# Hybrid block with routed experts on one core: bias row and expert shift moved to other engines, first residual tile by identity products, last expert's loads in quarters

### What is the reference?

```python
mod_x = (jax.nn.silu(c) @ w_mod[l] + b_mod[l])[:, None, :]
x_sh1, x_sc1, x_g1, x_sh2, x_sc2, x_g2 = jnp.split(mod_x, N_MOD, axis=-1)
hx = modulate(rmsnorm(x, g_mix[l]), x_sh1, x_sc1)       # h * (1 + scale) + shift
ux = hx @ w_in[l]
...                                                     # two state-space scans, pooling mixer
x = x + x_g1 * (jnp.concatenate([pool_x, ssm_x], axis=-1) @ w_out[l])
hx2 = modulate(rmsnorm(x, g_ffn[l]), x_sh2, x_sc2)
eidx, gate = route(hx2, w_router, b_router)             # top 2 of 32 experts
# each expert, for the tokens routed to it:
#   y = (silu(xb @ w_gate[e]) * (xb @ w_up[e])) @ w_down[e]
x = x + x_g2 * moe(hx2, eidx, gate, w_gate[l], w_up[l], w_down[l])
return rmsnorm(x, g_final)
```

### What does the change do?

Five edits: the bias row of the second third of the modulation is loaded later and added by VectorE (behind its state scan) where a bias product on TensorE and a copy on ScalarE stood; the experts' shift is no longer broadcast and added to the token rows, but added by ScalarE as it copies each gathered block; the gate row alone is broadcast, and its load stands behind the first load of the last third; the first token tile's residual enters PSUM by products with the identity; the last expert's second half of gate and up weights is loaded in quarters, and the scatter that stood behind its products stands ahead of them.

```diff
@@ SyncE
-            sp.dma_start(modrow[0:97:32], b_mod_rows.rearrange("j (r n) -> j r n", r=3)).then_inc(S("bmod_in"), 16)
...
             sp.dma_start(BC, ssm_bc).then_inc(S("bc_in"), 16)
+            sp.wait_ge(S("consts_set"), 3)
+            sp.dma_start(modrow[0:97:32], b_mod_rows.rearrange("j (r n) -> j r n", r=3)).then_inc(S("bmod_in"), 16)
...
             sp.wait_ge(S("pool_mm"), 1)
             last_third(3, 0)
-            sp.wait_ge(S("mod1_row"), 16)
-            sp.dma_start(ra[:, 6144:8192], row_dram[0:1].broadcast_to([P, 2048])).then_inc(S("g1_in"), 16)
-            sp.dma_start(sh2c, row_dram[0, D:2 * D].rearrange("(p k) -> p k", k=KD)).then_inc(S("sh2c_in"), 16)
             sp.wait_ge(S("pool_mm"), 2)
             gu_load(sp, 0, 0, 0, "up")
             for j in range(4):
                 sp.wait_ge(S("mod2_used"), 2 * j + 2)
                 last_third(j, 1)
+                if j == 0:
+                    sp.wait_ge(S("mod1_row"), 16)
+                    sp.dma_start(g1b, row_dram[0:1, 0:D].broadcast_to([P, D])).then_inc(S("g1_in"), 16)
+                    sp.dma_start(sh2c, row_dram[0, D:2 * D].rearrange("(p k) -> p k", k=KD)).then_inc(S("sh2c_in"), 16)
...
-            sp.wait_ge(S("outs_started"), NT)
+            sp.wait_ge(S("outs_started"), 1)
+            sp.wait_ge(S("outs_act"), 1)
...
+        def gu_quarters(eng, b, e):
+            for c, done in ((4, f"gu_in{b}1"), (6, "gu_early")):
+                at = slice(F * c, F * c + 2 * F)
+                for dst, src in ((Wg, w_gate), (Wu, w_up)):
+                    eng.dma_start(dst[b].rearrange("p k f -> p (k f)")[:, at],
+                                  src[0, e].rearrange("(p k) f -> p (k f)", k=KD)[:, at]).then_inc(S(done), 16)
...
+                        if last and b == 1 and half == 1:
+                            gu_quarters(sp, b, (4 * i + 2 + b) % NE)
...
@@ TensorE
-                if k == 0:
+                if k == 0 and r == 0:
                     pe.wait_ge(S("bmod_in"), 16)
...
-                                   start=False, stop=(k == KD - 1))
+                                   start=(r == 1 and k == 0), stop=(k == KD - 1))
...
             gate_product().then_inc(S("gate_mm"), 1)
+            for n in range(2):
+                mm = pe.matmul(ps[:, n, :], ident, x2[:, n // 2, 512 * (n % 2):512 * (n % 2) + 512], start=True, stop=False,
+                               skip_group_check=True)
+            mm.then_inc(S("outs_started"), 1)
...
+                    if last and k == 6:
+                        pe.wait_ge(S("gu_early"), 64)
...
-                gate_up(i, 3)
+                if last:
+                    scatter(1)
+                gate_up(i, 3, last=last)
                 turn_hidden(i, 2)
                 turn_hidden(i, 3)
-                if not first:
+                if not (first or last):
                     scatter(1)
@@ ScalarE
             act.copy(pT, ps[:, 2:4, :].rearrange("p a (g t) -> p (a g) t", g=2)).then_inc(S("pT_copy"), 1)
-            mod_rows(1, 6)
             act.wait_ge(S("modrow"), 2)
             act.dma_start(row_dram[0].rearrange("(j n) -> j n", j=4), modrow[0:97:32, 1, :]).then_inc(S("mod1_row"), 16)
             act.wait_ge(S("pool_mm"), 1)
...
-            for t in range(NT):
-                act.copy(ps[:, 2 * t:2 * t + 2, :].rearrange("p a n -> p (a n)"), x2[:, t, :]).then_inc(S("outs_started"), 1)
+            act.copy(ps[:, 2:4, :].rearrange("p a n -> p (a n)"), x2[:, 1, :]).then_inc(S("outs_act"), 1)
...
-                act.copy(xm[:, 2 * r:2 * r + 2], ps[:, GATHER[r], :].rearrange("p (k e s) -> p k e s", k=2, e=4)).then_inc(S("xm_ready"), 1)
+                for k in (2 * r, 2 * r + 1):
+                    mm = act.activation(xm[:, k], ps[:, GATHER[r], 256 * (k % 2):256 * (k % 2) + 256].rearrange("p (e s) -> p e s", e=4),
+                                        ACT.Identity, bias=sh2c[:, k:k + 1])
+                mm.then_inc(S("xm_ready"), 1)
@@ VectorE
             dve.memset(mhalf, -0.5).then_inc(S("consts_set"), 1)
+            dve.memset(modrow[:, 1, :], 0.0).then_inc(S("consts_set"), 1)
...
+            dve.wait_ge(S("mod_used"), 2 * KD)
+            tt(modrow[:, 1, :], modrow[:, 1, :], ps[:, 6, :], ALU.add).then_inc(S("modrow"), 1)
             dve.wait_ge(S("window_mm"), 1)
             dve.wait_ge(S("hp_ready"), 1)
             for k in range(KD):
                 mod_sum(k, 0)
...
-                dve.scalar_tensor_tensor(h2P[:, t, ks].rearrange("p k q -> p q k"), hn[t].rearrange("p (q k) -> p q k", k=KD)[:, :, ks],
-                                         rstd2[:, t:t + 1], sh2b.rearrange("p (q k) -> p q k", k=KD)[:, :, ks],
-                                         ALU.mult, ALU.add).then_inc(S("h2_rows"), 1)
+                dve.tensor_scalar(h2P[:, t, ks].rearrange("p k q -> p q k"), hn[t].rearrange("p (q k) -> p q k", k=KD)[:, :, ks],
+                                  rstd2[:, t:t + 1], None, ALU.mult).then_inc(S("h2_rows"), 1)
```

More of the change, by code:

```diff
@@ L170, in hybrid_block @@
         g1b = ra[:, 6144:7168]
-        sh2b = ra[:, 7168:8192]
         gffb = ra[:, 4096:5120]
@@ L385, in _, with second_two @@
             down_load(sp, lambda j: j, 1, (2,))
-            def second_two(i):
+            def second_two(i, last=False):
                 for b in range(2):
@@ L391, in second_two @@
                         sp.wait_ge(S("gu_half"), 8 * i + 2 * b + half + 1)
-                        gu_load(sp, b, (4 * i + 2 + b) % NE, half)
+                        if last and b == 1 and half == 1:
+                            gu_quarters(sp, b, (4 * i + 2 + b) % NE)
+                        else:
+                            gu_load(sp, b, (4 * i + 2 + b) % NE, half)
             def downs(i, half):
@@ L433, in _ @@
             down_load_one(sp, last_down, 0, (0, 1), "down_one0")
-            second_two(last_four)
+            second_two(last_four, True)
             down_load_one(sp, last_down, 0, (2, 3), "down_one0")
@@ L915, in _, with gate_up @@
             gather(1)
-            def gate_up(i, j, early_half=False):
+            def gate_up(i, j, early_half=False, last=False):
                 b = j % 2
@@ L1017, in _ @@
             four(0, False, True)
-            pe.wait_ge(S("outs_started"), NT)
+            pe.wait_ge(S("outs_act"), 1)
             pe.wait_ge(S("passes_ready"), 1)
```

### What did one profiled run look like?

How to read it: one execution, slowest core, us unless ns; L and a number is a source line. 1 busy time by engine, 2 the same in 40 slices (tenths; PEclk the granted TensorE clock), 3 DMA queues, 4 the chain that set the end, 5 groups by cost and what they waited for, 6 DMA issues and landing times.

```text
span 637.0 us, 9413 instructions
## 1 busy us (share of the span) xinstructions
PE 577.5 (91%) x3798; PEld 244.4 (38%) x3798; DVE 198.2 (31%) x435; ACT 137.2 (22%) x240; POOL 52.6 (8%) x103
## 2 busy tenths in 40 slices
PE   1999999999698997999999899979969997999996
PEld 0455564566442342333334233323423342334331
DVE  7998699969800020010002001000200020010003
ACT  8661351041312120101112020201110111102112
POOL 3895000012000000000000000000000000000001
PEclk9999999999799999999999899989998998999999
DMA  8996387999999899999999999999999999999992
GB/s 330 420 399 265 111 335 269 387 412 419 422 420 421 322 424 422 421 422 389 425 422 422 421 423 422 422 421 423 422 422 421 422 422 422 422 423 417 418 401 82
DMA packets 43498, 246.94 MB, mean 388 GB/s; under 512 B 4664, under 2 KB 7368, under 8 KB 17616
## 3 DMA queue, kind: packets, MB, share of 16 engines
q1 hardware_dynamic: 41960, 243.93, 93.7%
q10 hardware_dynamic: 1160, 1.59, 0.7%
q0 software_dynamic: 352, 1.07, 0.5%
HBM read 244.46 MB, written 2.11 MB: 387 GB/s over the span
## 4 chain that ended last, share of the span: by engine, by line
PE 68%; DMA 23%; DVE 3%; ACT 3%; issue 1%; SPq 1%; POOL 0%; POOLq 0%; DVEq 0%
PE ps L935 24%; DMA wts<-in_w_up 19%; PE ps L986 17%; PE ps L902 5%; DMA wts<-in_w_mod 4%; PE ps L670 4%; PE ps L908 2%; PE ps L683 2%; PE ps L769 2%; PE ps L565 2%; ACT ra L1222 1%; PE ps L703 1%; PE ps L951 1%; PE ps L824 1%; DVE rc L1282 1%
## 5 line engine op out<-in xcount | busy, mean ns | idle before, releaser
L935 PE MATMUL ps<-wts,ra 128*64 128x512 f32 x504 | 234.0, 616 | 25.4 <-DMA wts<-in_w_up 25.4
L936 PE MATMUL ps<-wts,ra 128*64 128x512 f32 x504 | 234.0, 616 | 0.0
L935 PEld LDWEIGHTS ps<-wts,ra 128*64 128x64 f32 x504 | 67.9, 141 | 170.4 <-issue 132.4
L986 PE MATMUL ps<-wts,ra 128*32 128x512 f32 x512 | 111.6, 593 | 0.7 <-DVE ra L1282 0.7
L986 PE MATMUL ps<-rc,ra 128*32 128x512 f32 x512 | 111.6, 593 | 0.0
L1282 DVE TENSOR_TENSOR ra<-ra,ps 128x256 f32<-128x256 f32 x32 | 13.5, 421 | 261.3 <-ACT ra L1228 261.3
L1222 ACT COPY ra<-ps 128x512 f32<-128x512 f32 x32 | 33.5, 1048 | 219.1 <-PE ps L936 219.1
L936 PEld LDWEIGHTS ps<-wts,ra 128*64 128x64 f32 x504 | 67.9, 141 | 0.0
L986 PEld LDWEIGHTS ps<-wts,ra 128*32 128x32 f32 x512 | 29.1, 110 | 74.1 <-issue 73.1
L1282 DVE TENSOR_TENSOR cb<-ps,ra 128x512 f32<-128x512 f32 x32 | 22.1, 692 | 102.7 <-PE ps L986 102.7
L1217 ACT COPY ra<-ps 128x512 f32<-128x512 f32 x32 | 18.8, 586 | 146.2 <-PE ps L902 146.2
(11 more groups left out here) (241 smaller groups left out, 523.5 us busy)
## 6 DMA issues: line engine op xcount, KB each, us to landing
wts<-in_w_up SPq DMA_DIRECT2D x63, 1024.0 KB, 16.7
wts<-in_w_gate SPq DMA_DIRECT2D x63, 1024.0 KB, 15.2
rc<-in_w_down SPq DMA_DIRECT2D x28, 1024.0 KB, 21.1
wts<-in_w_down SPq DMA_DIRECT2D x28, 1024.0 KB, 17.2
wts<-in_w_mod SPq DMA_DIRECT2D x17, 1024.0 KB, 13.8
r<-in_w_mod SPq DMA_DIRECT2D x5, 1024.0 KB, 10.4
wts<-in_w_out SPq DMA_DIRECT2D x2, 2048.0 KB, 11.4
wts<-in_w_down SPq DMA_DIRECT2D x6, 512.0 KB, 16.7
```

The lines of the kernel that those rows point to most:

```text
L935: pe.matmul(ps[0:64, 4 + b, :], st, gate_k, start=(k == 0), stop=(k == KD - 1))
L936: mm = pe.matmul(ps[64:128, 4 + b, :], st, up_k, start=(k == 0), stop=(k == KD - 1))
L986: mm = pe.matmul(ps[32 * j:32 * j + 32, BANKS[n], :], hid[:, j, f, SLOTS * t:SLOTS * t + SLOTS], Wd[j][:, f, 512 * h:512 * h + 512], start ...
```

### What were the times without the change?

| | |
|---|---|
| median of 3 runs | 639.44 us (636.99 to 640.97) |
| the profiled execution | 638.94 us, span 637.0 us |
| TensorE busy | 577.5 us (91%) |
| VectorE, ScalarE, GpSimd busy | 198.2, 137.2, 52.6 us |
| DMA | 246.94 MB, mean 388 GB/s |

### Faster or slower?

New time over old: 1.012, so slower.

The changed kernel took 647.32 us (median of four runs; 643.5 to 648.78) against 639.13 us before (four runs; 636.99 to 640.97): a ratio of 1.012, 95% interval 1.0065 to 1.0175. It is slower by about 8 us. The profiled execution took 648.78 us, its span is 647.0 us.

What follows compares the result with a forecast made beforehand. From about 112 us the loads set the end, with DMA moving about 420 GB/s and TensorE waiting for up weights. The sum was 639.4 + 3.2 - 0.4, about 642.2 us, range 638.0 to 646.0.

Steps and rivals of the forecast that it cites:

- best case: Before the first experts, the load queue holds through the 7 us delay; bytes and tail then give 636.5 us.
- How late the row is, and the mixer's start: Behind VectorE's scan: bias row ready near 117.8 us, mixer's products begin near 120.4 us, about 7 us later.
- The delay of the loads: Loads behind the state outputs (x, issued at 130.8 us) are held as long as the mixer, about 7 us.
- What the queue absorbs: At the x loads, 5 to 6 us of queued work, less 2 us, leaves DMA dry for 3 to 5 us.
- a little more: Extra time possibly lost when the first experts' buffers come free; no separate size given, net 2 to 5 us later there.
- The gains: Bytes 1.25 us, bias products up to 1 us, shorter VectorE row steps up to 1 us, end about 0.4 us.
- The loop and the end: Expert loop: slower gathered copies fit in TensorE's waits; end: scatter moved ahead gains about 0.4 us, quarters nothing.

### Why was the prediction wrong?

The prediction was 642.2 us, in a range of 638.0 to 646.0, most likely within 1% of before. Measured were 647.32 us, 1.2% slower. Its figure for the best case, in which the queue of loads hides the whole delay, was 636.5 us; its terms, 639.4 less 2 and less 0.4, give 637.0.

The main cause of the outcome is the one that the prediction named, and more costly than it said: ScalarE waits, in the middle of its program, for a row that VectorE adds only behind its state scan. It shows in three numbers. The kernel before with VectorE's addition of the row as its only edit took 646.69 us (ratio 1.0128). The changed kernel with the bias made on TensorE and ScalarE again took 636.98 us (0.9978). The changed kernel with only the wait and the row's store moved behind the four pooled activations took 637.96 us (0.9998), though the row itself was as late as ever.

Step by step:

- **How late the row is, and the mixer's start: right within 0.6 us.** The prediction put the row at 117.8 us and the start of the mixer's products at 120.4, about 7 us late. VectorE's addition began at 117.40 and ran 0.67 us, and the products began at 120.94, 7.4 us later than before.
- **The delay of the loads: too small, as the clock was left out.** The prediction carried the 7 us on unchanged to the loads of x. They came 9.0 us later (139.74 against 130.78). The 18 products that had taken 7.92 us took 9.45 us: TensorE had stood 8.82 us in front of them, and its granted clock was 0.50 from 117.2 to 123.8 us, the lower of its two levels of 1.2 and 2.4 GHz, in the end of that wait and the first products behind it; before, it was 1.00 throughout. The Trainium skill, "TensorE: Matmul & The Clock Gate", section "What's actually happening", says that an idle engine falls back to 1.2 GHz; the trace agrees, with 0.50 in 117.2 to 120.9 us, where no product ran. A second such stretch, 0.50 from 141.2 to 144.2 us, made 14 products behind the x loads take 4.07 us instead of 2.39, and the loads released behind them were 10.6 us late (153.59 against 142.96). The run with the bias edit alone has both; in both runs with the activations on time the clock stays at 1.00 there. What brought the second one on is not shown.
- **What the queue absorbs: the step that failed.** The prediction read 9.2 us to landing for the x loads against 2.7 us without a backlog, took 5 to 6 us of queued work from that, and let it absorb the delay once: DMA dry for 3 to 5 us, "a little more" at the buffers of the first experts, 2 to 5 us late in all. At the x loads about that happened: they and the four loads behind them landed 4.0 to 4.4 us late. Some of this is luck, as the delay (9.0 us for 7) and the backlog (7.7 us for 5 to 6, the first row below) were both larger than said. The "little more" was the term that was mis-sized: it came to 4.9 us. The next two groups of loads were each issued 10.6 us late and found little queued ahead of them. This table has four groups of loads, each released behind a pause; "left" is how long behind the group's first issue the load ahead of it landed, "late" how much later than before the group's last load landed.

```
group's first load   issued, before and after   left, before and after   late
x                    130.78    139.74             7.7    -2.4              4.3
up                   142.96    153.59             8.0     1.7              6.8
up                   159.54    170.17             6.5     2.6              9.2
gate                 178.38    188.01             5.0     4.6              9.1
```

  With 1.7 and 2.6 us left, DMA moved 297 GB/s from 154 to 158 us and 328 from 172 to 176; at the fourth group, with 4.6 us left, it moved 404 from 185 to 195 us, and the lag grew no more. A third dip, 283 GB/s from 164 to 168 us, is of another kind: there the 16 KB of the router bias, loaded by GpSimd, held 34.2% of the DMA engines' time, against 2.9% in 154 to 156 us before; why is not shown, and the run with the bias edit alone has the dip too (303 GB/s).

  The up load that TensorE waits for, the last of the fourth group, was issued 9.8 us later and landed 9.1 us later (201.00 against 191.18, 12.77 against 13.46 us to landing): the queue absorbed 0.7 us there, not 5. At 420 GB/s about five loads of 1024 KB pass in 12.77 us, so most of that time is the four loads issued ahead of it from 194 us on, which come late with it. The bytes moved agree:

```
window (us)     before GB/s   after GB/s
110 to 120          316          373
120 to 130          414          351
130 to 140          411          213
140 to 150          424          343
150 to 165          418          380
165 to 175          423          345
175 to 185          421          406
185 to 195          419          404
195 to 205          420          421
```

  Summed, the change moved 34.3 MB where before moved 38.8: 4.5 MB less, 10.7 us at 420 GB/s, of which the 512 KB that need not be moved any more are 1.25 us. The 9.4 us left answer to the 9.1 us by which the up weights land later.

- **The gains: smaller than forecast.** The prediction counted 1.25 us for the bytes, up to 1 us for the bias products, up to 1 us for the row steps and 0.4 us at the end. With the bias part undone the other edits together gained 1.4 us (ratio 0.9978), and beside the bias edit they gained nothing (646.69 us with it alone, 647.32 with all five). With the whole change and only ScalarE's order mended the gain was 0.4 us, not to be told from nothing (0.9998, interval 0.9983 to 1.0014); so no gain of the left-out bias products shows in the time. The row step of 128x512 fell from 1124 to 778 ns; the Trainium skill, "VectorE: DVE Perf Modes", section "Mode 2×_2P", says that an operation with one tensor source can read it through both ports, up to twice as fast, and that float32 has it too. The trace agrees in direction, at 1.4 times. Earlier compute ahead of the experts pays only while it sets the loads: in the run with ScalarE's order mended the last up load before the wait went out 4.7 us sooner than in the run with the bias part undone, and landed 1.0 us sooner.
- **The loop and the end: about nothing, as forecast.** The gathered copies went from 0.59 us for one copy to 0.84 for two, and no loss of it shows: the changed kernel was 9.1 us late when the first up weights landed and 9.2 us late when the last four experts' down products began (622.21 against 612.97 us). The scatter ahead of the last expert was expected to gain 0.4 us, the quarters nothing. The chain shows no load ahead of the last expert's products any more, so the scatter stands in TensorE's own work; what either is worth by itself was not measured. The span ends 10.0 us late in the profiled execution, 0.8 us more than the down products; about 0.7 us of it lie behind the last piece of the chain, which begins 9.3 us late (642.37 against 633.07 us), and no run shows the cause.

### What carries over to other kernels?

A wait in an in-order engine's program is priced by what stands behind it, not by the thing waited for: look for the next instruction whose consumer is on the path, and put the wait and what needs it behind that. Here, moving the wait and the 1.1 us issue of a store behind 1.6 us of activations gave back the whole loss (647.32 to 637.96 us). A backlog in front of one load does not cushion the whole stage: compare at every pause of the issues how long the load ahead still has to go with how late the next issue will be. Time from issue to landing alone overstates the cushion, as much of it can be loads issued just ahead, which would come late together with it.

### What did the runs show of the hardware?

TensorE's clock made a delay grow downstream. TensorE stood 8.82 us without products, the granted clock was 0.79 to 0.80 on average from 113 to 130 us (0.50 from 117.2 to 123.8), and the 18 products behind took 1.5 us more (9.45 against 7.92). A second stretch at 0.50, from 141.2 to 144.2 us, cost 1.7 us more. The run with the bias edit alone shows the first as well (9.44 us), and neither run with the activations on time does (7.92 us in both).

A queue with a load still in it was not yet a full queue: with 1.7 and 2.6 us of earlier loads left when the next group was issued, DMA moved 297 and 328 GB/s in the 4 us around their landing; with 4.6 us left it moved 404 GB/s in the 10 us around it.
